# Hybrid S5 and retention block on eight cores: own-row jobs dealt 2, 3, 2, and a tile ring that widens in two stages

## The diff under test

The early own jobs are dealt anew: two in window job 4, three in window job 5, and two in each of the four `m` jobs, with their PSUM banks dealt anew and the waits for banks moved by one job. All four steps of glu's first job now follow the last `v` step, where two of them stood before it. Window job 5 starts with its third bank and waits for the S5 state copies only ahead of its first; the first `step_inputs` stands two steps earlier. The ring of tiles takes five more places right after S5's outputs (`v` step 11) and three more after `v` step 13. The tables for q's rotation lie elsewhere, so that the second `m3d` load no longer waits for that rotation, and the `m3d` loads are issued in order. Two parts of the `m3` tables are made at other steps, and `own_outputs` issues its matmuls in another order.

```diff
@@ -65,13 +65,14 @@
 EARLY_JOBS = 13
-EARLY_BANKS = (7, 6, 7, 3, 2, 3, 6, 7, 3, 2, 6, 7, 3)
+EARLY_BANKS = (6, 7, 3, 2, 3, 6, 7, 3, 2, 6, 7, 2, 3)
 SPILLED = tuple(j for j in range(EARLY_JOBS) if OWN_JOBS[j][0] != "q")
...
 MORE_RAW = 8
+MORE_AT_ONCE = 5
@@ -117,22 +118,17 @@
             if job == 4:
-                add_owns((0, 1, 2), ((), (0, 1), (2, 3, 4), (5, 6, 7), (8, 9, 10, 11), (12, 13, 14, 15), (16, 17, 18, 19), (20, 21, 22, 23))[i])
+                add_owns((0, 1), ((), (0, 1), (2, 3), (4, 5), (6, 7), (8, 9), (10, 11, 12), (13, 14, 15))[i])
             if job == 5:
-                add_owns((3, 4, 5), ((), (0, 1, 2), (3, 4, 5), (6, 7, 8), (9, 10, 11), (12, 13, 14), (15, 16, 17), (18, 19, 20, 21, 22, 23))[i])
+                add_owns((2, 3, 4), ((), (0, 1, 2), (3, 4, 5), (6, 7, 8), (9, 10, 11), (12, 13, 14, 15), (16, 17, 18, 19), (20, 21, 22, 23))[i])
...
             add("m", m, i, ("r", 4 * m + i, 2 if i < 3 else 1))
-            if m < 3:
-                add_owns((2 * m + 6, 2 * m + 7), ((0, 1, 2, 3), (4, 5, 6, 7, 8), (9, 10, 11, 12), (13, 14, 15))[i])
-            else:
-                add_owns((12,), ((), (0, 1, 2), (3, 4, 5), (6, 7))[i])
+            add_owns((2 * m + 5, 2 * m + 6), ((0, 1, 2, 3), (4, 5, 6, 7, 8), (9, 10, 11, 12), (13, 14, 15))[i])
     for n in range(16):
-        if n == 15:
-            add_owns((13,), (0, 1))
         add("v", n // 8, n % 8, ("w", W_BASE["v"] + n, 2))
-    add_owns((13,), (2, 3))
+    add_owns((13,), (0, 1, 2, 3))
     for job in range(EARLY_JOBS, len(OWN_JOBS)):
@@ -191,14 +187,17 @@
-WIDE_AT = RAW_RING * -(-next(e for e, entry in enumerate(ENTRIES) if entry[3] > nth("v", 13) + RAW_RING // 2) // RAW_RING)
+WIDE_AT = RAW_RING * -(-next(e for e, entry in enumerate(ENTRIES) if entry[3] > nth("v", 11) + RAW_RING // 2) // RAW_RING)
...
         return e - RAW_RING if e >= RAW_RING else None
-    return e - RAW_RING - MORE_RAW if e >= WIDE_AT + MORE_RAW else None
+    n = e - WIDE_AT
+    if n >= RAW_RING + MORE_RAW:
+        return e - RAW_RING - MORE_RAW
+    return e - RAW_RING - MORE_AT_ONCE if MORE_AT_ONCE <= n < RAW_RING + MORE_AT_ONCE else None
@@ -206,7 +205,9 @@
     n = (e - WIDE_AT) % (RAW_RING + MORE_RAW)
-    return RAW_RING + n if n < MORE_RAW else n - MORE_RAW
+    if n < MORE_AT_ONCE:
+        return RAW_RING + n
+    return n - MORE_AT_ONCE if n < RAW_RING + MORE_AT_ONCE else n
@@ -240,9 +241,9 @@
 WINDOW_AT = {window_at(n): j for j, n in enumerate((18, 19, 21, 23, 25, 27, 28, 29))}
-M3_AT = {window_at(n): j for j, n in enumerate((30, 31, 32, 33, 34, 35, 36, 37))}
+M3_AT = {window_at(n): j for j, n in enumerate((30, 31, 32, 33, 34, 35))} | {window_at(35) + 1: 6, window_at(36): 7}
 TURN_AT = {window_at(n): j for j, n in enumerate((21, 22, 23, 26, 27, 29, 30, 31))}
-STEP_IN_AT = {t: j for j, t in enumerate([window_at(39) + 3] + [window_at(n) for n in range(41, 48)])}
+STEP_IN_AT = {t: j for j, t in enumerate([window_at(39) + 1] + [window_at(n) for n in range(41, 48)])}
 T_W = window_at(47)
@@ -370,8 +372,8 @@
         q_row = at("q_row", KZ + 6144, [P, QK])
-        q_cos = at("q_cos", KZ + 8192, [P, 2 * HEADS, HALF_QK])
-        q_sin = at("q_sin", KZ + 10240, [P, 2 * HEADS, HALF_QK])
+        q_cos = at("q_cos", ROPE, [P, 2 * HEADS, HALF_QK])
+        q_sin = at("q_sin", SF, [P, 2 * HEADS, HALF_QK])
         dmat_sb = at("dmat_sb", X + 12288, [P, 2, COLS])
@@ -408,7 +410,7 @@
-        more_raw_at = [UR, UR + 4096, UR + 8192, UR + 12288, KZ + 8192, S5 + 12288, S5 + 45056, S5 + 49152]
+        more_raw_at = [UR + 8192, UR + 12288, KZ + 8192, S5 + 12288, S5 + 49152, UR, UR + 4096, S5 + 45056]
         raw_of = ([raw[:, r] for r in range(RAW_RING)]
@@ -537,7 +539,7 @@
                 return ENTRIES[raw_before(e)][3]
-            return V_STEPS[13] if e >= WIDE_AT else -1
+            return V_STEPS[11 if raw_place(e) < RAW_RING + MORE_AT_ONCE else 13] if e >= WIDE_AT else -1
@@ -556,9 +558,10 @@
                 elif e >= WIDE_AT:
-                    sp.wait_ge(g_full, 1)
                     sp.wait_ge(y_full, 8)
-                    sp.wait_ge(step_done, V_STEPS[13] + 1)
+                    if raw_place(e) >= RAW_RING + MORE_AT_ONCE:
+                        sp.wait_ge(g_full, 1)
+                        sp.wait_ge(step_done, V_STEPS[13] + 1)
                 src = {"x": xT, "w": wstream, "r": xrow, "s": xrow}[source][index]
@@ -621,7 +624,7 @@
             bias_after = first_entry_after(V_STEPS[6])
-            tables_after = first_entry_after(V_STEPS[9])
+            tables_after = min(first_entry_after(V_STEPS[9]), WIDE_AT - 1)
             zs_after = first_entry_after(V_STEPS[13])
@@ -861,7 +864,7 @@
-                    pool.wait_ge(q_rotated, 1)
+                    pool.wait_ge(step_done, nth("m", 14) + 1)
                 if j == 0:
@@ -874,7 +877,7 @@
                 pool.wait_ge(stored, 4 * 16)
-            for j in (0, 2, 1, 3, 4, 5, 6, 7):
+            for j in range(8):
                 load_m3(j)
@@ -1417,6 +1420,8 @@
                 dve.wait_ge(own_taken, own_order(own_job("q")))
+                dve.wait_ge(k_own_ready, 1)
+                dve.wait_ge(scan_done, 1)
                 rotate(q_row[:, :].rearrange("p (g d) -> p g d", d=HALF_QK), q_cos, q_sin, q_row[:, :], PAST, q_rotated)
@@ -1632,14 +1637,14 @@
                     if job == 5:
-                        pe.wait_ge(state_act, 4 * step_inputs_before(t))
+                        pe.wait_ge(own_taken, own_order(0))
                     if job >= 3:
...
                     pe.wait_ge(state_act, 4 * step_inputs_before(t))
-                    pe.wait_ge(own_taken, own_order(2 * job + 4))
+                    pe.wait_ge(own_taken, own_order(2 * job + 3))
                     if job == 0:
@@ -1648,30 +1653,28 @@
                     pe.wait_ge(mt_lo_ready, 12)
+                    pe.wait_ge(own_taken, own_order(EARLY_JOBS - 2))
                     if job == 1:
                         pe.wait_ge(own_taken, own_order(EARLY_JOBS - 1))
-                elif job < 3:
-
-                    if job < 2:
-                        pe.wait_ge(u_taken, 3)
-                        pe.wait_ge(m2_taken, 2 * turns_before(t))
-                        pe.wait_ge(lags_taken, 2 * turns_before(t))
-                    else:
-                        pe.wait_ge(own_taken, own_order(0))
-                elif job < 6:
-
-                    if job < 5:
+                elif job < 2:
+
+                    pe.wait_ge(u_taken, 3)
+                    pe.wait_ge(m2_taken, 2 * turns_before(t))
+                    pe.wait_ge(lags_taken, 2 * turns_before(t))
+                elif job < 5:
+
+                    if job < 4:
                         pe.wait_ge(u_taken, 4)
                     else:
-                        pe.wait_ge(own_taken, own_order(3))
-                elif job < 8:
+                        pe.wait_ge(own_taken, own_order(2))
+                elif job < 7:
                     pe.wait_ge(kz_ready, 5)
-                    if job == 7:
+                    if job == 6:
                         pe.wait_ge(k_own_ready, 1)
...
-                    pe.wait_ge(mt_lo_ready, 4 * ((job - 6) // 2))
+                    pe.wait_ge(mt_lo_ready, 4 * ((job - 5) // 2))
                 else:
@@ -1713,14 +1716,16 @@
                 if job == 5 and i == 0:
-                    order = [(k, n) for k in range(2) for n in range(3)] + [(k, 3) for k in range(2)]
+                    order = [(k, n) for n in (2, 0, 1, 3) for k in range(2)]
                 for at, (k, n) in enumerate(order):
...
                     bank = bank_of[n]
+                    if job == 5 and i == 0 and (k, n) == (0, 0):
+                        pe.wait_ge(state_act, 4 * step_inputs_before(t))
                     if job == 5 and i == 0 and (k, n) == (0, 3):
-                        pe.wait_ge(own_taken, own_order(2))
+                        pe.wait_ge(own_taken, own_order(1))
                     if kind == "u":
@@ -1738,7 +1743,7 @@
                 x_hi_rows, x_lo_rows = entry(e)
-                last = own_bank(2 * m + 5) % 4 if i == 0 else 4
+                last = own_bank(2 * m + 4) % 4 if i == 0 else 4
                 order = [(k, n) for k in range(ENTRIES[e][2]) for n in range(4) if n != last]
@@ -1748,7 +1753,7 @@
-                        pe.wait_ge(own_taken, own_order(2 * m + 5))
+                        pe.wait_ge(own_taken, own_order(2 * m + 4))
                     cols = slice(P * n, P * n + P)
@@ -1873,12 +1878,13 @@
                 for a in range(4):
+                    banks = [psum[:, 1 + par, P * a:P * a + P] for par in range(2)]
                     for par in range(2):
                         hd = 2 * a + par
+                        T.matmul(banks[par], s_dec[:, par, P * a:P * a + P], v_row[:, V_HEAD * hd:V_HEAD * hd + V_HEAD], start=True, stop=False)
+                    for par in range(2):
                         rows = slice(64 * par, 64 * par + 64)
```

(5 more changed lines are left out.)

## The program it belongs to

```python
h = rms_norm(x, norm_pre)
u_s, z_s, q, k, v, z_r, gl_s, gl_r = split(h @ w_in)   # 1024, 1024, 512, 512, 1024, 1024, 2048, 2048 columns
y = s5_scan(u_s)                    # 64 groups of 16 inputs, 64 complex states, + d_skip * u
g = gelu(y)
y_s = g * sigmoid(g @ w_glu + b_glu) * silu(z_s)
y_r = per_head_rms(chunkwise_retention(rotary(q), rotary(k), v)) * silu(z_r)
m = sigmoid(gl_s) * (y_s @ w_proj_s5) + sigmoid(gl_r) * (y_r @ w_proj_ret)
x = x + rms_norm(m @ w_out, norm_post)
```

## Baseline

| what | value |
|---|---|
| median of the timed executions | 739.03 us (lowest 738.66) |
| the profiled execution, its own time | 741.15 us |
| its span on the slowest core (core 5) | 739.4 us, the eight cores 726.5 to 739.4 us |
| granted TensorE clock of core 5 and over the cores | 0.977; 0.977 to 0.989 |
| TensorE busy | 705.0 us, 95% |
| VectorE, ScalarE, GpSimd busy | 526.2, 416.1, 130.8 us |
| DMA | 192.06 MB, mean 260 GB/s |
| chain that ended last | TensorE 70%, DMA 14%, VectorE 10%, ScalarE 3% |
| the costliest split groups | VectorE `rests` 224 times 1221 ns, ScalarE `heads` 224 times 1052 ns |

### Its profile

The page is one execution under the profiler, slowest core; times in us unless marked ns, Lnnn a source line. Parts: engine busy times, 40 slices in busy tenths (PEclk is TensorE's granted clock), DMA queues, the critical chain, the costliest instruction groups (busy, mean ns, idle before and its releaser), DMA issues.

```text
span 739.4 us, 9268 instructions; the slowest of 8 cores (726.5 to 739.4 us)
## 1 busy us (share of the span) xinstructions
PE 705.0 (95%) x3522; PEld 578.2 (78%) x3522; DVE 526.2 (71%) x562; ACT 416.1 (56%) x510; POOL 130.8 (18%) x236
## 2 busy tenths in 40 slices
PE   7999999999999996999989999999998999989995
PEld 4878888888888785888868788888787887767764
DVE  3542599597698855245889788887982355979886
ACT  4564753443323545577774566647373346757774
POOL 4888882000000010010000000004101000102100
PEclk9999999999999998999999999999998999999998
DMA  7699758567579999678865786879987769999993
GB/s 235 216 292 300 242 185 216 191 199 247 207 194 296 312 299 323 216 268 285 281 239 181 270 290 221 284 257 291 291 262 231 263 194 320 333 315 332 341 337 135
DMA packets 71373, 192.06 MB, mean 260 GB/s; under 512 B 23456, under 2 KB 23584, under 8 KB 71072
## 3 DMA queue, kind: packets, MB, share of 16 engines
q1 hardware_dynamic: 62144, 162.19, 68.9%
q0 software_dynamic: 6016, 21.40, 8.9%
q10 hardware_dynamic: 3168, 7.87, 2.7%
HBM read 174.13 MB, written 17.30 MB: 259 GB/s over the span
## 4 chain that ended last, share of the span: by engine, by line
PE 70%; DMA 14%; DVE 10%; ACT 3%; issue 2%; ACTq 0%; DVEq 0%; SPq 0%; POOL 0%; POOLq 0%
PE psum L1610 21%; PE psum L1611 20%; PE psum L1612 20%; DMA raw<-in_wstream 7%; DVE rests L1195 4%; DMA more_raw<-in_wstream 3%; PE psum L1825 2%; DMA raw<-in_xT 2%; PE psum L1841 2%; DMA m_ring<-m3d 1%; ACT heads L921 1%; ACT state L989 1%; DVE mt L1409 1%; DMA raw<-in_xrow 1%; PE psum L1924 1%
## 5 line engine op out<-in xcount | busy, mean ns | idle before, releaser
L1195 DVE TENSOR_TENSOR rests<-raw,heads 128x1024 fp32r<-128x1024 f32 (+1 forms) x224 | 267.9, 1221 | 167.4 <-ACT heads L921 164.6
L921 ACT ACTIVATE heads<-raw 128x1024 fp32r<-128x1024 f32 (+1 forms) x224 | 234.1, 1052 | 194.8 <-PE psum L1612 101.5
L1610 PE MATMUL psum<-heads,x_hi 128*128 128x512 f32 x360 | 144.6, 402 | 10.7 <-ACT state L989 5.8
L1611 PE MATMUL psum<-heads,x_lo 128*128 128x512 f32 x360 | 141.9, 394 | 0.0
L1612 PE MATMUL psum<-rests,x_hi 128*128 128x512 f32 x360 | 141.9, 394 | 0.0
L1610 PE MATMUL psum<-x_hi,heads 128*128 128x512 f32 x256 | 101.1, 395 | 1.6 <-DVE rests L1195 1.6
L1612 PE MATMUL psum<-x_lo,heads 128*128 128x512 f32 x256 | 99.8, 390 | 0.0
L1611 PE MATMUL psum<-x_hi,rests 128*128 128x512 f32 x256 | 99.6, 389 | 0.0
L1610 PEld LDWEIGHTS psum<-heads,x_hi 128*128 128x128 f32 x360 | 68.5, 190 | 29.0 <-ACT state L989 6.2
L1612 PEld LDWEIGHTS psum<-rests,x_hi 128*128 128x128 f32 x360 | 68.5, 190 | 14.6
L1611 PEld LDWEIGHTS psum<-heads,x_lo 128*128 128x128 f32 x360 | 68.6, 191 | 13.4
(11 more groups left out here) (238 smaller groups left out, 1039.8 us busy)
## 6 DMA issues: line engine op xcount, KB each, us to landing
raw<-in_wstream SPq DMA_DIRECT2D x208, 512.0 KB, 5.9
more_raw<-in_wstream SPq DMA_DIRECT2D x32, 512.0 KB, 18.2
raw<-in_xrow SPq DMA_DIRECT2D x28, 512.0 KB, 5.9
raw<-in_xT SPq DMA_DIRECT2D x16, 512.0 KB, 6.4
turned<-u_stage SPq DMA_DIRECT2D x16, 256.0 KB, 6.8
m2d<-m_stage ACTq DMA_DIRECT2D x8, 512.0 KB, 3.7
m3d<-m_stage POOLq DMA_DIRECT2D x8, 512.0 KB, 7.9
u_ring<-turned POOLq DMA_DIRECT2D x8, 512.0 KB, 6.7
```

What stands on the lines that cost most here:

```text
L921: A.activation(heads[:, n % HEADS_RING, 0:tiles, :], src[:, 0:tiles, :], ACT.Copy).then_inc(head_ready, 1)
L1195: V.tensor_tensor(rests_of[raw_place(e)][:, 0:tiles, :], src[:, 0:tiles, :], hi[:, 0:tiles, :], ALU.subtract).then_inc(rest_ready, 1)
L1610: T.matmul(bank, a_hi, b_hi, start=first, stop=False)
L1611: T.matmul(bank, a_lo, b_hi, start=False, stop=False)
```

## Expected

TensorE was taken to bound the kernel, busy nearly throughout with a few holes. On the profiled core 6 + 3 + 4 - 2 = 11 us, so 739 - 11 = 728, said as 729.0 us, range 720 to 738.

## Measured

New time over old: 1.0216, so slower.

In its first executions, beside the kernel before, the changed kernel took 755.72 us as the median of four (755.32 to 759.54), and the kernel before 746.94 us (738.66 to 756.89, the 739.03 us from above among them). The ratio is given as 1.0216, with a 95% interval of 1.0154 to 1.0277; the medians of all timed executions, 755.72 and 746.94 us, stand at 1.012. The forecast was 729 us, in a range of 720 to 738 us. The same code was timed again in two later sessions and took 740.51 and 741.22 us, where the kernel before took 740.45 and 740.72 us.

What follows compares the result with a forecast made beforehand.

Steps and rivals of the forecast that it cites:

- three holes of TensorE: Before window job 5, at S5's outputs and in the last stretch: the change takes away 6, 3 and 4 us.
- new waits: Last m job, eight own tiles more beside VectorE's scan, and one job less ahead of the holes: 2 us lost waiting for rests.
- the slowest of the eight cores: Sets the kernel's time; other cores will have smaller holes, so not all of the profiled core's 11 us shows.
- The first hole: Before window job 5: TensorE waits 5.8 us for S5 state copies, then slow clock costs about 2 us; 6 us saved.
- The second hole: At S5's outputs: TensorE waits 2.7 us for a table from HBM; 3 us saved with its slow clock.
- The ring that grows five places earlier: Last stretch, limited by loads: five places more, two v steps earlier, hold five tiles more before it; 4 us saved.
- strongest way to the other side: Window job 5 and last m job: VectorE and denser loads make stalls as large as those removed; 741 us.

## Review

### Why the prediction was wrong

The forecast was that three holes of TensorE would shrink by 6, 3 and 4 us, that new waits would cost 2 us, and that the kernel would go from 739 to 729 us. The first session measured 755.72 us, a ratio of 1.0216.

**The main cause of the measured 2% is a low granted clock on pairs of cores, and no later session ties it to the change. The forecast had no term for it.** In all six of the first executions at least one pair of cores had a mean clock of 0.951 or less, and those cores took about 747 to 758 us; the others took 725 to 738 us. The forecast took the slowest of the eight cores to be slowed by its waits and the low clock behind them alone, and that step failed first. In the profiled execution cores 0 and 1 stood at 0.81 of full clock from 381 us to about 540 us: 40 matmuls in 10 us where core 5 issues 45 or 46, and core 1 reached the first `v` step at 563.2 us, against 544.8 us on average for the six cores that were not held. That is 18.4 us, and the slowest core sets the time.

The same code in two later sessions showed such a pair (a mean clock below 0.955) in 1 of 12 executions each time and took 740.51 us (ratio 1.0014, 0.9985 to 1.0042) and 741.22 us (1.0009, 0.9985 to 1.0032). The kernel before showed it too, in 13 of 93 executions, of up to 809.9 us, and in the first session itself two of its four executions took 754.86 and 756.89 us, though their clocks are not on record. With these in, the first session's medians are 755.72 and 746.94 us, 1.2% apart; the 2% comes from a count that left them out and took in three executions of the changed kernel with a low clock. The chip and hour of the first session were not tried again, so that they work together with the change there is not excluded.

The Trainium skill, page "TensorE: Matmul & The Clock Gate", section "Seeing it yourself", tells of a third state of the clock at 13/16 of full, set by a limit on the current, and the trace agrees in the level, 0.812. It describes that state as one of a whole die. In the four profiled executions with such a stretch a pair of cores was held while the other two cores of its die had mean clocks of 0.977 to 0.995, and there the measurement decides. In all 15 executions of 766 us or more, though, both pairs of one die had a mean clock of 0.96 or less, and no profile of one of these is on record. What brings it about stays open. The first theory, that the long stop of all cores ahead of the `m` steps brings it, fell: with the stop in place the changed kernel shows a held pair in 2 of 24 later executions, and stretches at 0.812 began at 510, 539 and 627 us in three other kernels. One hint is left: the kernel before with the stop added had six such executions in twelve, where the kernel before had five in 29 in that session, and it was not run again.

**Apart from these held pairs the change is worth nothing, because new waits, with the low clock behind them, cost 10 to 13 us (4.4 us, and 6 to 8.5 us) where the forecast charged 2 us.** In the two later sessions the ratios were near 1.001. The forecast's terms one by one:

- *The first hole, 5.8 us of waiting for the S5 states and a low clock behind it (forecast 6 us).* It is gone: no core of the changed kernel waits for the state copies, where the cores before waited 1.6 to 5.8 us, and the clock stays at 1.00 from 260 to 360 us. The forecast took its size from the core with the largest hole. The cores waited 3.7 us on average before, so on average the wait was worth less; what the low clock behind it was worth was not taken apart.
- *The second hole, 2.7 us for an `m3d` table (forecast 3 us).* It is gone too; the cores waited 2.1 us on average for it before, and none does now. From the first `v` step to the first wr step the cores take 78.9 us instead of 84.6 us, 5.7 us less, with either way of growing the ring.
- *The ring that grows five places earlier (forecast 4 us).* With the ring growing late again, in the changed kernel with its two own steps put back (next point), the time was 739.12 us for 736.07 us: 3.1 us, and 2.2 us by the executions without a held pair. Against the old ring the mechanism was right, and the size somewhat too large; against the kernel before nothing of it shows, as the stretch in question took 99.8 us before and 100.0 us after. The loads give part of the second hole's gain back: with the old ring that stretch, from the first wr step to the last out step, took 104.1 us, probably because TensorE arrives there sooner and finds fewer tiles loaded. With the new ring it takes 100.0 to 102.1 us.
- *New waits (forecast 2 us).* This is the term of the sum that failed. It was sized by the density of the last `m` job, without counting which own steps stand between the last k step and the first `m` step. The diff leaves four of them instead of six, and leaves VectorE the same chain to `kz_lo`, the low half of the rotated k rows that the first `m` step needs. All eight cores wait 4.5 to 5.8 us there, where all eight waited 2.3 us for `rests` before, and the clock drops behind it, mostly for 6.8 us where it was 3.4 us. With the two steps put back, and nothing else changed, the kernel took 736.07 us instead of 740.51 us in the same session, 4.4 us. Taking the two steps away from the kernel before made that one slower by a ratio of 1.0063 (1.0034 to 1.0093), and by 3.7 us in the executions without a held pair.
- *The rest of that term.* Even with the two steps put back the time from the first `m` step to the first `v` step is 174.2 to 176.6 us in three profiled executions, against 157.7 + 10.4 = 168.1 us, the time before and eight own steps more: 6 to 8.5 us too long, the largest loss of all. Low clocks are in it, and waits for rests, which grew from 0.8 to 2.7 us a core before to 3.7 to 9.0 us. This is the term the forecast had in mind, eight own tiles more beside the scan on VectorE, and it was mis-sized: in the changed kernel 6.4 us of the loss are in the last `m` job alone (49.9 us, against 33.1 + 10.4 us). The traces show the scan and not the loads as what ends last there: on core 5 a tile is rounded by 501.45 us, VectorE is in a block of scan instructions until 507.11 us, and TensorE waits 2.64 us for the tile's rests behind it; a second block of 6.5 us is followed by a wait of 3.6 us. Placing the own steps of the last `m` job later in it left this time as it was (176.5 us against 176.6 us), with one wait of 4.8 us behind a block instead of two. A kernel with the scan cut up or moved was not run.

The sum without the held pairs then is 2.7 us gained up to the first `m` step, with the stop already paid out of it, 8.4 us lost in the `m` jobs, and 5.5 us gained behind them, on the cores not held: -0.2 us, where the forecast had 11 us for the core it read. The changed kernel with the two own steps put back is 0.3 to 0.6% faster than the kernel before (ratios 0.9971, 0.9944 and 0.9963 in three sessions), and that is what the change would be worth with them.

The forecast did name, as its strongest way to the other side, new stalls with drops of the clock as large as those removed, and a time of 741 us for it. That is where the two later sessions landed, and much of it by that way; a clock of 0.81 over 150 us it did not have.

### What to carry to other kernels

When work is dealt anew among stages, count for each hand-over how much independent work is left between the producer's last step and the consumer's first, and hold it against the chain on the other engine: two own steps of 1.30 us each, moved to earlier windows, cost 4.4 us. Read the holes of all cores and not only those of the slowest, whose holes are the largest by selection. A long block of other work on the engine that prepares the tiles needs the same count. And when the slowest of eight cores sets the time, look at the clock of every core before believing a 2% difference, and time the same code in a second session.

### What the runs showed of the hardware that was not expected

- A granted clock of 0.81 for 103 to 160 us of an execution, in one piece or with short drops to 0.50 between, in pairs of cores (0 and 1, 4 and 5, 6 and 7 in the profiled executions), beside cores of the same die without it. It has 40 matmuls of 512 columns in 10 us, for 46 at full clock, and no wait shows it.
- It came in 6 of 6 executions in one session and in 1 of 12 of the same code in each of two others. In the longest executions (766 us and more, 15 of them over all kernels) both pairs of one die had mean clocks of 0.81 to 0.96.
- A stop of TensorE of 4.5 to 5.8 us was followed by a clock of 0.50 for 3.4 or 6.8 us, the waits of 2.3 us before by one of 3.4 us on seven cores (core 5 at 385 us).
